# Wider weight rows, a re-ordered second pair and a last pair of its own, in a streamed mixture of experts

### What does this kernel compute?

```python
logits = (xt @ w_router + b_router)
top_val, top_idx = lax.top_k(logits, TOP_K)              # 4 of 32 experts
gate = jax.nn.softmax(top_val, axis=-1)
...
gu = xb @ w_gate_up[e] + b_gate_up[e]                    # 1024 x 2048 per expert
g_ = jnp.minimum(gu[..., ::2], SWIGLU_LIMIT)
u_ = jnp.clip(gu[..., 1::2], -SWIGLU_LIMIT, SWIGLU_LIMIT)
act = (u_ + 1.0) * (g_ * jax.nn.sigmoid(SWIGLU_ALPHA * g_))
return act @ w_down[e] + b_down[e]                       # 1024 x 1024 per expert
...
h = h + moe_ffn(rmsnorm(h, norm_moe[l]), ...)
return rmsnorm(h, norm_final)
```

### What was edited?

The rows of a weight matrix that one partition holds are now four neighbours and no longer two. In pairs 2 to 14 a gate/up load is 4 MB with rows of 32 KB; a down load is 2 MB with rows of 16 KB in all pairs but the last. The first, second and last pair keep 2 MB gate/up loads (the second pair's first two are 1 MB), and the last pair's down loads stay at 1 MB. The second pair's chunks 4 to 7 go to the four extra slots, and its first two down loads are issued ahead of its gate/up chunks 8 to 15. The last pair has code of its own: the SwiGLU and the turns of its first expert are done inside the gate/up of the second, down is done for one expert after the other, each into a bank whose two partition halves hold the two column halves of the result, and each expert has its own combine. The additions of `h` and of the down bias into the `wide` banks move to the last pair. In the final scaling, one of the four half tiles is multiplied by its gain ahead of the root and scaled on ScalarE.

```diff
+UP_ROWS, DOWN_ROWS = 4, 4
+UP_LOAD, DOWN_LOAD = 4, DOWN_ROWS // 2
+FIRST, SECOND, STEADY, LAST, SPILL = range(5)
...
+            if kind == FIRST and RING <= n < 2 * UP_CHUNKS:
+                return n
+            if kind == SECOND and 4 <= n < 8:
+                return RING + n - 4
...
+        def up_loads(kind):
+
+            if kind == SECOND:
+                return [(0, 1), (1, 1)] + [(n, 2) for n in range(2, 2 * UP_CHUNKS, 2)]
+            size = 2 if kind in (FIRST, LAST) else UP_LOAD
+            return [(n, size) for n in range(0, 2 * UP_CHUNKS, size)]
+
+        def down_loads(kind):
+            size = 1 if kind == LAST else DOWN_LOAD
+            return [(n, size) for n in range(2 * UP_CHUNKS, PAIR_CHUNKS, size)]
...
-        up_v = w_gate_up[0].rearrange("e (c p k) n -> e c p (k n)", k=2, p=P)
-        down_v = w_down[0].rearrange("e (c p k) n -> e c p (k n)", k=2, p=P)
+        up_v = w_gate_up[0].rearrange("e (c p k) n -> e c p (k n)", k=UP_ROWS, p=P)
+        down_v = w_down[0].rearrange("e (c p k) n -> e c p (k n)", k=DOWN_ROWS, p=P)
...
+            def load_up(experts, kind, n, size):
+
+                m = n % UP_CHUNKS
+                cols = slice(m % UP_ROWS * SLOT, (m % UP_ROWS + size) * SLOT)
+                src = up_v[bass.ds(experts[n // UP_CHUNKS], 1), m // UP_ROWS].rearrange("e p n -> p (e n)")[:, cols]
+                sp_.dma_start(place(kind, n, size), src).then_inc(slot_landed[slot_of(kind, n)], 16)
...
-            for n in (0, 2):
-                used(sp_, 0, n + 1)
-                ring_up((2, 3), n)
-            for n in range(2 * UP_CHUNKS, PAIR_CHUNKS):
-                used(sp_, 0, n - RING)
-                ring_down((0, 1), n)
-
-            def refill(p, experts, start=0):
-
-                for n in range(start, 2 * UP_CHUNKS, 2):
-                    used(sp_, p - 1, n + 1 + RING) if n < RING else used(sp_, p, n + 1 - RING)
-                    ring_up(experts, n)
-                for n in range(2 * UP_CHUNKS, PAIR_CHUNKS):
-                    used(sp_, p, n - RING)
-                    ring_down(experts, n)
-
-
-            for n in range(2):
-                used(sp_, 0, RING + 2 * n + 1)
-                up_pair((2, 3), len(extra) + 2 * n, extra_pair[n], extra_landed[n])
-
-            refill(1, (2, 3), 2 * len(extra))
-            refill(2, (4, 5))
-            with sp_.Fori(3, PAIRS) as p:
-                refill(p, (p * 2, p * 2 + 1))
+                load_up((0, 1), FIRST, n, 2)
+
+
+            for n, size in up_loads(SECOND):
+                if n < 4:
+                    used(sp_, 0, n + size - 1)
+                    load_up((2, 3), SECOND, n, size)
+            for n, size in down_loads(FIRST):
+                used(sp_, 0, n + size - 1 - RING)
+                load_down((0, 1), FIRST, n, size)
+            for n, size in up_loads(SECOND):
+                if 4 <= n < 8:
+                    used(sp_, 0, n + size - 1 + 8)
+                    load_up((2, 3), SECOND, n, size)
+            for n, size in down_loads(SECOND):
+                if n < 20:
+                    used(sp_, 0, turn_of(n + size - 1))
+                    load_down((2, 3), SECOND, n, size)
+            for n, size in up_loads(SECOND):
+                if n >= 8:
+                    used(sp_, 0, turn_of(n + size - 1 + RING)) if n < RING else used(sp_, 1, n + size - 1 - RING)
+                    load_up((2, 3), SECOND, n, size)
+            for n, size in down_loads(SECOND):
+                if n >= 20:
+                    used(sp_, 1, n + size - 1 - RING)
+                    load_down((2, 3), SECOND, n, size)
+
+            def refill(p, kind, experts):
+
+                for n, size in up_loads(kind):
+                    if n < RING:
+                        used(sp_, p - 1, turn_of(n + size - 1 + RING))
+                    else:
+                        used(sp_, p, n + size - 1 - RING)
+                    load_up(experts, kind, n, size)
+                for n, size in down_loads(kind):
+                    used(sp_, p, n + size - 1 - RING)
+                    load_down(experts, kind, n, size)
+
+
+            with sp_.Fori(2, PAIRS - 1) as p:
+                refill(p, STEADY, (p * 2, p * 2 + 1))
+            refill(PAIRS - 1, LAST, (EXPERTS - 2, EXPERTS - 1))
...
+            def last_experts(p):
+
+                act.wait_ge(g_made, p * 2 + 1)
+                act.activation(sig, g_sb, ACT.Sigmoid, scale=ALPHA).then_inc(sig_made, 1)
+                act.wait_ge(act_turned, p * 2 + 1)
+                act.activation(actT[:, 0, :, :].rearrange("p j c -> p (j c)"), misc[:, 0, :], ACT.Copy)\
+                    .then_inc(actT_made, 1)
+                act.wait_ge(put_turned, p + 1)
+                act.activation(put_last.rearrange("p b t c -> p (b t c)"), misc[:, 1, :], ACT.Copy).then_inc(put_made, 1)
+                act.wait_ge(g_made, p * 2 + 2)
+                act.activation(sig, g_sb, ACT.Sigmoid, scale=ALPHA).then_inc(sig_made, 1)
+                act.wait_ge(act_turned, p * 2 + 2)
+                act.activation(actT[:, 1, :, :].rearrange("p j c -> p (j c)"), misc[:, 1, :], ACT.Copy)\
+                    .then_inc(actT_made, 1)
+                used(act, p, 19)
+                act.activation(y_last[:, 0, :], misc[:, 0, :], ACT.Copy).then_inc(y_first, 1)
+                preload(ACT.Sqrt)
+                used(act, p, PAIR_CHUNKS - 1)
+                act.activation(y_last[:, 1, :], misc[:, 2, :], ACT.Copy).then_inc(y_made["act"], 1)
...
+                def down(b, bank, between):
+
+                    for m in range(DOWN_CHUNKS):
+                        chunk = down_chunk(LAST, b, m)
+                        chunk_landed(pe, p, LAST, chunk)
+                        for f in (2 * m, 2 * m + 1):
+                            for n in range(2):
+                                at = f % 2 * D + n * BANK
+                                last = pe.matmul(bank[SLOTS * n:SLOTS * (n + 1), :],
+                                                 actT[:, b, f % 4, SLOTS * (f // 4):SLOTS * (f // 4 + 1)],
+                                                 place(LAST, chunk, 1)[:, at:at + BANK],
+                                                 start=(f == 0), stop=(f == 7), skip_group_check=True)
+                        last.then_inc(chunk_used, 1)
+                        between(m)
+
+                def in_down_first(m):
+                    if m == 1:
+                        pe.wait_ge(put_made, p + 1)
+                        turn_act(p, 1, misc[:, 1, :])
+
+                def in_down_second(m):
+                    if m == 1:
+                        pe.wait_ge(y_first, 1)
+                        for t in range(T):
+                            combine_last(0, t)
+
+                pe.wait_ge(y_made["act"], p)
+                pe.wait_ge(y_made["dve"], p)
+                up_bias(p, 0)
+                gate_up(p, LAST, 0, in_first)
+                up_bias(p, 1)
+                gate_up(p, LAST, 1, in_second)
+                pe.wait_ge(actT_made, p * 2 + 1)
+                down(0, misc[:, 0, :], in_down_first)
+                pe.wait_ge(gu_freed, p * 2 + 2)
+                pe.wait_ge(actT_made, p * 2 + 2)
+                down(1, misc[:, 2, :], in_down_second)
+                pe.wait_ge(y_made["act"], p + 1)
+                for t in range(T):
+                    combine_last(1, t).then_inc(summed, 1)
...
+                if t == 1:
+                    dve.tensor_tensor(xn[:, 1, 0:BANK], wide[:, 2, :], gain_row[:, 0:BANK], ALU.mult)\
+                        .then_inc(gained, 1)
                 dve.wait_ge(root_made, 4 + t + 1)
                 dve.reciprocal(stats[:, 4, 5, t:t + 1], stats[:, 4, 4, t:t + 1]).then_inc(rstd_made, 1)
                 dve.wait_ge(rstd_made, 4 + t + 1)
-                for half in range(2):
+                for half in (0, 1) if t == 0 else (1,):
```

More of the change, by code:

```diff
@@ L264, in wait_misc_free @@
                 pe.wait_ge(misc_freed[who], frees(who, name))
-        def slot_of(n):
-            return n % RING
[L271 to L300, removed]
+        def slot_of(kind, n):
+            if kind == FIRST and RING <= n < 2 * UP_CHUNKS:
+                return n
+            if kind == SECOND and 4 <= n < 8:
+                return RING + n - 4
+            return n % RING
@@ new lines, in place @@
+        def place(kind, n, size):
+            s = slot_of(kind, n)
+            if s >= RING:
+                s -= RING
+                return extra_pair[s // 2][:, s % 2 * SLOT:(s % 2 + size) * SLOT]
+            return ring[:, s:s + size, :].rearrange("p a n -> p (a n)")
+        def up_loads(kind):
[3 more added lines that the diff above has]
+            return [(n, size) for n in range(0, 2 * UP_CHUNKS, size)]
@@ new lines, in down_loads, with load_count, of_kind @@
+        def down_loads(kind):
+            size = 1 if kind == LAST else DOWN_LOAD
+            return [(n, size) for n in range(2 * UP_CHUNKS, PAIR_CHUNKS, size)]
```

(200 more changed lines are left out.)

64 lines of the change are left out of this document (40 added, 24 removed).

### Where does the old version spend its time?

How to read it: one execution, slowest core, us unless ns; L and a number is a source line. 1 busy time by engine, 2 the same in 40 slices (tenths; PEclk the granted TensorE clock), 3 DMA queues, 4 the chain that set the end, 5 groups by cost and what they waited for, 6 DMA issues and landing times.

```text
span 1290.1 us, 15581 instructions
## 1 busy us (share of the span) xinstructions
PE 1181.8 (92%) x6158; PEld 638.7 (50%) x6158; DVE 362.3 (28%) x712; ACT 252.1 (20%) x389; POOL 229.2 (18%) x113
## 2 busy tenths in 40 slices
PE   6989999999899999999998989898898989898987
PEld 6978997888734434343442424242433424242423
DVE  3658865543412202121120111120211211111202
ACT  5776554455300000000000000000000000000002
POOL 6739956774200000000000000000000000000000
PEclk9989999999899999999999999999999999999999
DMA  8725624466988999999999999999999999999995
GB/s 219 217 92 164 196 99 136 158 197 230 369 336 361 426 425 424 425 427 425 427 424 429 424 428 426 427 425 426 427 424 427 425 428 425 429 424 429 424 426 237
DMA packets 81042, 454.48 MB, mean 352 GB/s; under 512 B 9888, under 2 KB 38736, under 8 KB 48240
## 3 DMA queue, kind: packets, MB, share of 16 engines
q1 hardware_dynamic: 79264, 452.85, 86.4%
q10 hardware_dynamic: 1744, 1.14, 0.3%
HBM read 452.92 MB, written 1.05 MB: 352 GB/s over the span
## 4 chain that ended last, share of the span: by engine, by line
PE 53%; DMA 22%; issue 11%; POOL 10%; DVE 3%; ACT 1%; POOLq 0%; DVEq 0%; SPq 0%
DMA ring<-in_w_gate_up_dram 22%; PE misc L1203 20%; PE misc L1260 17%; POOL w_lo L501 10%; PE misc L1172 5%; PE wide L905 2%; PE wide L883 2%; PE wide L1180 1%; PE misc L1189 1%; PE wide L912 1%; DVE scratch L1693 1%; DVE scratch L1709 1%; ACT scratch L817 1%; PE misc L1220 1%; PE misc L1084 0%
## 5 line engine op out<-in xcount | busy, mean ns | idle before, releaser
L1203 PE MATMUL misc<-ring,scratch 128*64 128x512 f32 x1984 | 445.6, 598 | 36.1 <-DMA ring<-in_w_gate_up_dram 36.1
L1203 PEld LDWEIGHTS misc<-ring,scratch 128*64 128x64 f32 x1984 | 134.6, 137 | 329.8 <-issue 252.3
L501 POOL TENSOR_TENSOR w_lo<-ring,w_hi 128x1024 fp32r<-128x1024 f32 x88 | 223.0, 2554 | 101.2 <-ACT w_hi L586 101.1
L1260 PE MATMUL misc<-ring,scratch 128*64 128x512 f32 x1024 | 223.3, 593 | 13.6 <-ACT scratch L817 13.6
L1692 DVE TENSOR_SCALAR scratch<-misc 128x512 f32<-128x512 f32 x32 | 22.1, 692 | 516.4 <-PE misc L1203 516.4
L1260 PEld LDWEIGHTS misc<-ring,scratch 128*64 128x64 f32 x1024 | 84.5, 137 | 141.3 <-issue 139.5
L586 ACT ACTIVATE w_hi<-ring 128x1024 fp32r<-128x1024 f32 x88 | 92.6, 1056 | 72.2 <-PE wide L883 44.8
L883 PE MATMUL wide<-aT_hi,w_hi 128*128 128x256 f32 x384 | 78.0, 285 | 3.8 <-DVE aT_lo L1358 3.8
L1172 PE MATMUL misc<-scratch,h 128*128 128x128 f32 x544 | 70.3, 289 | 10.6 <-DVE scratch L1693 9.1
L883 PE MATMUL wide<-aT_lo,w_hi 128*128 128x256 f32 x384 | 77.3, 283 | 0.0
L1172 PEld LDWEIGHTS misc<-scratch,h 128*128 128x128 f32 x544 | 67.1, 201 | 14.4 <-issue 12.9
(11 more groups left out here) (271 smaller groups left out, 967.3 us busy)
## 6 DMA issues: line engine op xcount, KB each, us to landing
ring<-in_w_gate_up_dram SPq DMA_DIRECT2D x124, 2048.0 KB, 22.8
ring<-in_w_down_dram SPq DMA_DIRECT2D x128, 1024.0 KB, 24.8
ring<-in_w_in_dram SPq DMA_DIRECT2D x20, 1024.0 KB, 5.3
ring<-in_w_kv_dram SPq DMA_DIRECT2D x8, 1024.0 KB, 5.2
ring<-in_w_out_dram SPq DMA_DIRECT2D x8, 1024.0 KB, 5.0
ring<-in_w_q_dram SPq DMA_DIRECT2D x4, 1024.0 KB, 5.0
ring<-in_w_o_dram SPq DMA_DIRECT2D x4, 1024.0 KB, 5.1
xbc<-in_w_gate_up_dram SPq DMA_DIRECT2D x2, 2048.0 KB, 11.0
```

The source lines that it names most:

```text
L501: pool.tensor_tensor(w_lo[:, n % UNITS, :, :], slot_view(slot)[:, KH * half:KH * (half + 1), :], w_hi[:, n % UNITS, :, :], ALU.subtract).t ...
L1203: last = pe.matmul(ps[SLOTS * half:SLOTS * (half + 1), n * BANK:(n + 1) * BANK], xsel[:, k, SLOTS * b:SLOTS * (b + 1)], weights(p, chunk)[ ...
L1260: last = pe.matmul(pair_ps[0][SLOTS * b:SLOTS * (b + 1), n * BANK:(n + 1) * BANK], actT[:, b, f % 4, SLOTS * (f // 4):SLOTS * (f // 4 + 1) ...
```

### What were the times without the change?

| | us |
|---|---|
| median of three executions | 1293.76 |
| lowest, highest | 1292.89, 1294.83 |
| the profiled execution | 1292.09 |
| its span in the trace | 1290.1 |
| TensorE matmul busy | 1181.8 (92%) |
| VectorE busy | 362.3 (28%) |
| ScalarE busy | 252.1 (20%) |
| GpSimd busy | 229.2 (18%) |

### What was expected?

DMA was taken to set the pace while the expert weights stream. From 1293.8 us, 6.5 (longer rows), 2 (second pair) and 4.5 (tail with final scaling) came off, giving 1281 us, 1270 to 1291 in 8 of 10 cases.

### Faster or slower?

New time over old: 1.013, so slower.

The changed kernel takes 1311.31 us, the median of four executions (1306.30 to 1315.42); the kernel before, timed beside it, takes 1294.30 us. The ratio is 1.013 with a 95% interval of 1.0112 to 1.0149: slower, where 1281 us was forecast. The profiled execution took 1312.98 us, its span is 1311.1 us.

What follows compares the result with a forecast made beforehand.

Steps and rivals of the forecast that it cites:

- on the path, because DMA sets the pace: Expert weight stream, about 430 to 1273 us: DMA engines set the time, so the 6.5 us saved on loads shorten the kernel.
- The saving by longer rows: Middle pairs' gate/up and down loads: doubled row lengths take off 3 us and 3.5 us, 6.5 us together.
- The re-ordered second pair: Queue hole at 396 to 408 us: re-ordered loads fill 5 us, a new hole at the third pair takes back 3.
- The tail: After the last weights land: only about one down chunk (1.7 us) follows; end about 4 us earlier, final scaling perhaps 0.5.
- The counter-case: Middle pairs: 4 MB loads leave three ring units, freed too late; 26 us lost against 13 gained, 1307 us; slower 0.10.

### Why was the prediction wrong?

**The main cause was not in the sum.** The forecast was 1281 us, the measured time 1311.31. The change of the weight rows from two to four neighbours for each partition sets not only the loads. It sets the order in which the gather, the matmuls that collect the next pair's tokens, reads `h` as its weights: every fourth column and not every second. That made the gather's weight load 329 ns instead of 196 and the gather 7.73 us instead of 4.03 in every pair, and the prediction had no term for it. With the same loads and a contiguous copy of `h` for the gather, the kernel took 1290.52 us (ratio 0.9986 to before, where the change has 1.013): the strided gather is the measured slowdown. It made the last weights land 19 us later than in that run (1285.4 against 1266.4). By the rates, as an estimate, some 8 us of this are holes of the queue in the first three pairs (13.6 against 5.2), and some 11 us the lower rate from 700 to 1240 us (420 and 424 GB/s against 431 and 430). The Trainium skill bears on the weight load: "SBUF — State Buffer", section "Door 1: The DMA port swizzle", says that SBUF has lines of 16 bytes and that at least two accesses to a line are needed for full speed. By that rule a step of two float32 values is free and a step of four is not, and the gather's loads agree: 192 ns contiguous, 196 at a step of two, 329 at a step of four. The page also gives four float32 values as how far one can stride for free; for this weight load the measurement says otherwise. TensorE's turns of the activations fit neither, as told below: 211 ns at a step of four.

**The step that failed: "on the path, because DMA sets the pace".** It held for the kernel before and was taken over to the kernel after. Before, TensorE was 90% busy in the steady part (269.4 of 300 us), about 6 us a pair to spare of 59, and part of that are waits for the SwiGLU. 3.7 us more in each pair, which stand in the chain of waits, used it up: a period of the loop took 60.24 us, where the loads of a pair at full rate take 58.5, and the rate fell to 420 GB/s in place of a rise. In the first three pairs, where TensorE is behind in any case, the same 3.7 us opened holes of 13.6 us in all.

**The saving by longer rows came, and was somewhat larger.** It was put at 6.5 us. With the contiguous gather the steady rate was 431 GB/s against 426 before; for the 327.2 MB of 13 middle pairs that is 327.2 MB / 426 GB/s less 327.2 MB / 431 GB/s, 768 - 759 = 9 us, and the last weights landed 7 us earlier. With the down loads changed and gate/up loads of 2 MB in 16 KB rows as before, the rate was 428; with gate/up loads of 4 MB in 16 KB rows it was 429. So about 2 of the 5 GB/s come with the down loads, whose rows and size were changed together, and about 2 with the 32 KB rows. "DMA: Bandwidth & Descriptors" of the Trainium skill, section "Where 436 GB/s comes from", gives 435.2 GB/s as the ceiling of the ports; 431 lies just under it.

**The re-ordered second pair: a net gain of 2 us, not found.** The re-ordered loads were to fill a hole of 5 us, and a new hole at the third pair to take back 3 of it. With the contiguous gather the rates 410 and 376 between 400 and 460 us lose 30 x (20 + 54) / 430 = 5.2 us, as much as the one hole before. The hole moved. In the changed kernel itself the holes grew to 13.6 us.

**The tail: a gain of 4.5 us, with the wrong sign.** The prediction let only about one chunk of matmuls follow the last landing, which took TensorE to keep up with the loads. It overlooked that the change also moves 7.0 us of matmuls, additions of `h` and of the down bias, into the last pair. With the contiguous gather 23.6 us passed from the last landing (1266.4) to the end of the span, against 16.7 before, which eats the 7 us that the loads had won. With those matmuls left out as well, and so a part of the sum missing, the kernel took 1282.83 us, and 15.4 us passed from the last landing (1266.4 again) to the end. So even then the gain is 1.3 us and not 4.5: 5.3 us of matmuls still follow the last landing, where one chunk is some 1.7.

Without the gather's cost the kernel is at 1290.52 us, 9.5 us above the forecast. By the traces the tail (4.5 us not gained and 6.9 lost) and the second pair (2 us not gained) account for 13.4 us, and the rows gave back some 2.5.

**The counter-case had nearly the time, by luck.** The prediction named 1307 us for 4 MB loads that free the ring too late, so that the queue idles 2 us in each of the 13 middle pairs. With 4 MB loads and the gather's old step of two the kernel took 1292.61 us, ratio 0.9996, so the loads alone cost nothing. With the slow gather the period of 60.24 against 58.5 us is such an idle queue, but where the counter-case had 26 us for it the steady part lost some 11, and the first three pairs and the tail made up the rest. The size of a load matters only together with a TensorE that has no time to spare: the slow gather costs 0.7% with 2 MB loads (1301.04 us) and 1.3% with 4 MB. The chains of waits fit that. With 2 MB loads and the slow gather a pair takes TensorE 58.25 us without a wait for a load, about the time of the loads; with 4 MB loads each period holds a wait for a load that was issued at the end of the pair before. That is read from the chains; no run changed this wait by itself.

### What carries over to other kernels?

A layout constant of a load is also the access pattern of every operand that must match it: follow it to each matmul that reads in that order, and price weight loads at their new step. "Bound by DMA" is a margin and not a property; here it was a few us of TensorE in a pair of 59, and a cost of 3.7 us in a link of the chain was enough. Work that is moved out of a crowded stage has to fit where it lands: count the matmuls of the last stage before you call the tail shorter.

### What was not expected of the hardware?

TensorE's turns (transposes) of the activations read their weights with the same new step, four and not two float32 values, and hardly changed: their weight load is 211 ns (median) in the changed kernel and 207 before, while the gather's went from 196 to 329. The turns of `h` show the same at 341 us, 212 ns at a step of four and 209 at a step of two; contiguous turns of `h`, at 264 to 274 us, took 140 ns. So a turn's weight load was dearer already at a step of two, the gather's only at four. Why they differ is open; no run took them apart.

TensorE's granted clock can fall after a wait for loads. In the run with the contiguous gather it was 0.72 over six us, a mix of its two levels of 1.2 and 2.4 GHz, behind a stretch with 4.58 us of matmuls in 6:

```profile
706.00:712.00 6.00, 4.58 (x22) 1.54 (x17) 1.95 (x3) 0.63 (x1) 0.00 (x0) 1.00 1.02 437
712.00:718.00 6.00, 5.54 (x17) 1.70 (x18) 0.72 (x2) 0.00 (x0) 0.00 (x0) 0.72 1.00 431
```

Sixteen gate/up matmuls took 5.34 us there and 3.65 us in the next pair. It does not take 4 MB loads: with 2 MB gate/up loads and the gather's old step the clock was 0.75 from 796 to 802 us.
